# A latents' projection moved into the context's feed-forward stage, and the context's next keys and values behind the latents' one

## What was changed

The latents' output projection runs inside the context's feed-forward stage, before its last step: four PSUM banks of the `wb` group take it (`gemm_late`), VectorE adds it to the latents (`residual_late`) and the latents' norm follows. The latents' columns are made before the last `dn` of that stage. The latents' feed-forward stage comes right behind. The context's residual and norm run while that stage's first step is under way, and the context's columns are made after that step. The context's keys (1 tile) and values (1 tile) come behind the latents' stage, and after the keys VectorE does the latents' norm for the next layer. The gates are loaded in the new order, and `head_bank` takes the other pair of banks (`odd`). The number of weight tiles, matmuls and transposes is the same. The diff, without passages that only pass the new arguments on:

```diff
--- before.py
+++ after.py
@@ -357,7 +357,7 @@
         for layer in (0, 1):
             for n in (1, 2, 3):
                 prm_loads.append([(0, rowb(A[f"l{layer}_ln{n}_g"])), (1, rowb(A[f"l{layer}_ln{n}_b"]))])
-        for cnd, layer, part in ((1, 0, 2), (1, 0, 5), (0, 0, 2), (0, 0, 5), (0, 1, 2), (0, 1, 5)):
+        for cnd, layer, part in ((1, 0, 2), (0, 0, 2), (1, 0, 5), (0, 0, 5), (0, 1, 2), (0, 1, 5)):
             prm_loads.append([(0, gate_of(cnd, layer, part))])
 
         ada = [A["ada_w_2"][i] for i in range(2)]
...
@@ -481,15 +481,17 @@
                     for m in range(1, 5):
                         step(i, m)
                     c.leave(loops)
+                if late is not None:
+                    late()
                 for m in range(1 + 4 * loops, steps):
                     step(0, m)
                 dn(0, 2 * steps)
 
-            def ffn(layer):
+            def ffn(layer, late=None):
                 gu = gu_w[layer].rearrange("k (f n) -> k f n", n=P)
                 dn = dn_w[layer].rearrange("(f p) n -> f p n", p=P)
                 gated(lambda q, f: gu[:, q * 8 + f, :], lambda q, f: gu[:, q * 8 + (f + F_FFN // P), :],
-                      lambda q, f: dn[q * 8 + f], F_FFN // P)
+                      lambda q, f: dn[q * 8 + f], F_FFN // P, late)
 
             def moe(layer):
 
@@ -574,11 +576,10 @@
             gemm(diff_out, 0, D)
             by256(diff_in, D, 2 * D)
             by256(diff_in, 0, D)
+            ffn(0, lambda: gemm(diff_out, 0, D))
             ffn(0)
-            gemm(diff_out, 0, D)
+            cols256(gqa_in, D)
             cols256(gqa_in, D + 256)
-            cols256(gqa_in, D)
-            ffn(0)
             cols256(gqa_in, D + 256)
             cols256(gqa_in, D)
             by256(gqa_in, 0, D)
@@ -721,19 +722,20 @@
                                         x_hi[:, k, :], x_lo[:, k, :], k == 0, k == KC - 1)
                     tile_end(ins)
 
-            def heads_t(k_tiles, q_tiles, wide, turned, at=0):
-
-
-                freed = c.get("wb")
-                pe.wait_ge(y_freed, c.get("y"))
+            def heads_t(k_tiles, q_tiles, wide, turned, at=0, odd=0):
+
+
+                freed, free = c.get("wb"), c.get("y")
 
                 def sums(j):
                     c.add("head")
+                    if j == 0:
+                        pe.wait_ge(y_freed, free)
                     pe.wait_ge(head_copied, c.get("head"))
                     if j >= 2:
                         pe.wait_ge(wb_freed, freed + j - 1)
                     if j < k_tiles:
-                        ins = pe.matmul(head_bank(j, 0), ones[wide][:, :], head_squares[j % 2], start=True, stop=True)
+                        ins = pe.matmul(head_bank(j + odd, 0), ones[wide][:, :], head_squares[j % 2], start=True, stop=True)
                     else:
                         per = 1 if wide else 2
                         own = ones[wide][:, 0:1] if wide else ones[wide][:, 0:P:64]
@@ -762,9 +764,23 @@
                     ins = pe.transpose(bank[:, j * P:(j + 1) * P], src, ident[:, :])
                 ins.then_inc(wb_full, 1)
 
-            def gated(n_f, at=0, between=None):
-                pair = y_wait(2)
+            def gemm_late(groups):
+
+
+                for _ in range(groups):
+                    banks = [wb_wait() for t in range(NT)]
+                    for h in range(2):
+                        hi, lo = tile_wait()
+                        for kk in range(4):
+                            k = 4 * h + kk
+                            for t in range(NT):
+                                ins = parts(banks[t], at_hi[:, k, t * P:(t + 1) * P], at_lo[:, k, t * P:(t + 1) * P],
+                                            hi[:, kk * 512:(kk + 1) * 512], lo[:, kk * 512:(kk + 1) * 512], k == 0, k == KC - 1)
+                        tile_end(ins)
+
+            def gated(n_f, at=0, between=None, late=None, last=None):
                 x_hi, x_lo = ats[at]
+                state = {}
 
                 def gu():
                     bank = wb_wait()
...
@@ -788,7 +807,7 @@
                             for n in range(2):
                                 at = j * D + n * 512
                                 ins = parts(PS[:, 2 * ((pair + n) % 2) + t, :], s_hi, s_lo, hi[:, at:at + 512],
-                                            lo[:, at:at + 512], first and j == 0, last and j == 1)
+                                            lo[:, at:at + 512], first and j == 0, end and j == 1)
                     tile_end(ins)
 
                 steps, loops = steps_of(n_f)
@@ -807,8 +826,12 @@
                     for _ in range(4):
                         step()
                     c.leave(loops)
+                if late is not None:
+                    gemm_late(late)
                 for _ in range(1 + 4 * loops, steps):
                     step()
+                if last is not None:
+                    to_at(last, wait=False)
                 dn(False, True)
 
             def attention(n, s_groups, scores, n_chunks, pv, fill=None):
@@ -935,15 +958,11 @@
                 heads_t(0, 4, 0, True)
                 diff_attention(1)
 
-                gated(F_FFN // P, at=1, between=HL)
-                gemm(1)
-                to_at(V[:, 2:4, :], wait=False)
-                gemm(1)
+                gated(F_FFN // P, at=1, between=HL, late=2, last=HL)
                 at_wait()
+                gated(F_FFN // P, between=V[:, 2:4, :])
+                heads_t(1, 0, 1, False, at=1, odd=1)
                 gemm(1, 256, at=1)
-                heads_t(1, 0, 1, False, at=1)
-                to_at(HL)
-                gated(F_FFN // P)
 
             def cross(layer):
                 if layer == 1:
...
@@ -1454,8 +1473,13 @@
                     assert c.get("split") - before == LOOP_TILES
                     c.leave(loops)
                     c.add("split", LOOP_TILES * (loops - 1))
+                if late is not None:
+                    late()
                 for _ in range(1 + 4 * loops, steps):
                     step()
+                if last is not None:
+                    act.wait_ge(he_ready, c.get("gu"))
+                    last()
                 c.add("tile")
 
             def attention(n, s_groups, nk, kind, scale, o_at=None, evac=None, chunks=None, fill=None):
...
@@ -1664,22 +1688,28 @@
                 to_at(shifts(1, 0, 1), 1)
                 heads_t(0, 4, 0, True)
                 diff_attention(1)
-                gated(F_FFN // P, True)
-                c.add("y", 2)
+                def late():
+
+                    c.add("wb", 4)
+                    tiles(4)
+                    rms()
+                    prm()
+
+                def context_rows():
+
+                    act.wait_ge(he_ready, c.get("gu"))
+                    to_at(shifts(1, 1, 0), 1)
+                    act.wait_ge(wb_freed, c.get("wb"))
+                    prm()
+
+                gated(F_FFN // P, to_at, late, lambda: to_at(shifts(0, 0, 1)))
+                c.add("y", 4)
                 rms(XC)
-                prm()
-                c.add("y", 2)
-                tiles(2)
-                to_at(shifts(1, 1, 0), 1)
-                tiles(2)
+                gated(F_FFN // P, context_rows)
                 rms()
-                prm()
+                heads_t(1, 0, 1, False, odd=1)
                 c.add("y", 1)
                 tiles(1)
-                heads_t(1, 0, 1, False)
-                to_at(shifts(0, 0, 1))
-                c.add("y", 2)
-                gated(F_FFN // P)
 
             def norm():
                 for t in range(NT):
@@ -1796,7 +1826,6 @@
             context_and_latents()
             act.dma_start(TAB[:, :].rearrange("p (t c) -> p t c", t=NT),
                           A["c_ax128"].rearrange("(t p) c -> p t c", p=P)).then_inc(tab_landed, 16)
-            rms()
             to_at(shifts(0, 1, 0))
             c.add("y", 1)
             prm()
@@ -1975,7 +2004,24 @@
                 scale(1)
                 dve.tensor_copy(mv[:, 0, 0:1], mv[:, 0, 1:2]).then_inc(prm_used, 1)
 
-            def residual_gate(per_pair, to_rms=True, rows=X):
+            def residual_late():
+
+
+                prm_wait()
+                for p in range(2):
+                    tiles(2)
+                    part = slice(p * 512, (p + 1) * 512)
+                    for t in range(NT):
+                        gated_rows = QTf[:, (2 * p + t) * 512:(2 * p + t + 1) * 512]
+                        freed(dve.tensor_tensor(gated_rows, bank(), PRM[:, 0, part], ALU.mult))
+                        ins = dve.tensor_tensor(X[:, t, part], X[:, t, part], gated_rows, ALU.add)
+                        if p:
+                            ask(ins)
+                        else:
+                            D1(ins)
+                dve.tensor_copy(mv[:, 0, 0:1], mv[:, 0, 1:2]).then_inc(prm_used, 1)
+
+            def residual_gate(per_pair, to_rms=True, rows=X, scratch=PBf):
 
```

(51 more changed lines are left out.)

## What the kernel has to compute

```python
def rmsnorm(x, g):
    x32 = x.astype(jnp.float32)
    y = x32 * lax.rsqrt(jnp.mean(x32 * x32, axis=-1, keepdims=True) + NORM_EPS)
    return (y * g.astype(jnp.float32)).astype(x.dtype)

def modulate(t, shift, scale):
    return t * (1 + scale) + shift

def swiglu(t, w_gu, w_down):
    gate, up = jnp.split(t @ w_gu, 2, axis=-1)
    return (jax.nn.silu(gate) * up) @ w_down
...
def gqa_attention(h, hc, w_in, w_out, q_norm, k_norm, ctx_out):
...
    q, k, v = project(h)
    qc, kc, vc = project(hc)
...
    keys = jnp.concatenate([kc, k], axis=2)
    vals = jnp.concatenate([vc, v], axis=2)
    y = finish(sweep_query_blocks(lambda qb: attend(qb, keys, vals), q))
...
def second_block(x, c, ctx, c_ctx, ...):
    xc = ctx
...
    for i in range(DEPTH):              # DEPTH = 2
        last = i == DEPTH - 1
...
        h = modulate(rmsnorm(x, norm1_g[i]), sh1, sc1)
        hc = modulate(rmsnorm(xc, norm1_g[i]), csh1, csc1)
...                                     # i = 0: diff_attention, i = 1: gqa_attention
        x = x + g1 * y
        x = x + g2 * swiglu(modulate(rmsnorm(x, norm2_g[i]), sh2, sc2), ffn_w_gu[i], ffn_w_down[i])
        if not last:
            xc = xc + cg1 * yc
            xc = xc + cg2 * swiglu(modulate(rmsnorm(xc, norm2_g[i]), csh2, csc2), ffn_w_gu[i], ffn_w_down[i])
    return x
```

## Baseline

| | |
|---|---|
| median of 3 runs | 2321.1 us (2314.33 to 2323.04) |
| the profiled execution | 2323.68 us, span 2321.9 us |
| mean granted TensorE clock | 0.924 |
| PE busy | 1981.4 us (85%) |
| PEld busy (weight loads, beside PE) | 1490.7 us (64%) |
| DVE busy | 760.8 us (33%) |
| ACT busy | 736.1 us (32%) |
| POOL busy | 1005.7 us (43%) |
| DMA | 477.04 MB, mean 205 GB/s |

### One profiled run, no edit

The page is one execution under the profiler, slowest core; times in us unless marked ns, Lnnn a source line. Parts: engine busy times, 40 slices in busy tenths (PEclk is TensorE's granted clock), DMA queues, the critical chain, the costliest instruction groups (busy, mean ns, idle before and its releaser), DMA issues. The chain is left out here.

```text
span 2321.9 us, 29302 instructions
## 1 busy us (share of the span) xinstructions
PE 1981.4 (85%) x11525; PEld 1490.7 (64%) x11525; DVE 760.8 (33%) x1392; ACT 736.1 (32%) x1024; POOL 1005.7 (43%) x784
## 2 busy tenths in 40 slices
PE   7779878999678886999969897789996998887998
PEld 5456554444346763444448586489986997756997
DVE  3453132111432123111154846841243113453112
ACT  3332221000232330100044544544443444444442
POOL 6226400000344630000066185059885888405896
PEclk9779898999889997999989798899998999998999
DMA  7636748999877657999963053036553665303662
GB/s 256 186 81 205 215 121 346 409 409 409 284 209 225 182 147 243 368 409 409 409 210 127 20 190 108 20 100 191 181 172 108 191 182 186 114 23 104 190 188 91
DMA packets 296005, 477.04 MB, mean 205 GB/s; under 512 B 17786, under 2 KB 197996, under 8 KB 295756
## 3 DMA queue, kind: packets, MB, share of 16 engines
q1 hardware_dynamic: 289260, 458.63, 59.4%
q10 hardware_dynamic: 6624, 16.73, 2.2%
HBM read 474.15 MB, written 1.15 MB: 205 GB/s over the span
## 5 line engine op out<-in xcount | busy, mean ns | idle before, releaser
L604 POOL TENSOR_TENSOR w_lo<-raw,w_hi 128x512 fp32r<-128x512 f32 x780 | 1005.5, 1324 | 1298.0 <-ACT w_hi L1344 1297.9
L668 PE MATMUL PS<-at_hi,w_hi 128*128 128x256 f32 x1680 | 490.2, 292 | 29.6 <-DVE at_lo L1852 15.7
L669 PE MATMUL PS<-at_lo,w_hi 128*128 128x256 f32 x1680 | 483.1, 288 | 0.0
L670 PE MATMUL PS<-at_hi,w_lo 128*128 128x256 f32 x1680 | 482.8, 287 | 0.0
L1344 ACT ACTIVATE w_hi<-raw 128x2048 fp32r<-128x2048 f32 x195 | 371.7, 1909 | 345.7 <-PE PS L670 339.2
L668 PEld LDWEIGHTS PS<-at_hi,w_hi 128*128 128x128 f32 x1680 | 331.0, 197 | 42.2 <-issue 17.0
L669 PEld LDWEIGHTS PS<-at_lo,w_hi 128*128 128x128 f32 x1680 | 330.8, 197 | 3.6 <-issue 2.6
L670 PEld LDWEIGHTS PS<-at_hi,w_lo 128*128 128x128 f32 x1680 | 330.3, 197 | 0.0
L668 PE MATMUL PS<-w_hi,at_hi 128*128 128x512 f32 (+1 forms) x480 | 190.6, 397 | 29.5 <-POOL w_lo L604 7.1
L669 PE MATMUL PS<-w_lo,at_hi 128*128 128x512 f32 (+1 forms) x480 | 187.5, 391 | 0.0
L670 PE MATMUL PS<-w_hi,at_lo 128*128 128x512 f32 (+1 forms) x480 | 186.6, 389 | 0.0
(11 more groups left out here) (298 smaller groups left out, 2364.7 us busy)
## 6 DMA issues: line engine op xcount, KB each, us to landing
raw<-ffn_w_gu SPq DMA_DIRECT2D x132, 512.0 KB, 4.9
raw<-ada_w SPq DMA_DIRECT2D x128, 384.0 KB, 6.2
raw<-l_e_gate SPq DMA_DIRECT2D x80, 512.0 KB, 11.3
raw<-ffn_w_down SPq DMA_DIRECT2D x66, 512.0 KB, 4.0
raw<-l_e_up SPq DMA_DIRECT2D x64, 512.0 KB, 8.4
raw<-l_e_down SPq DMA_DIRECT2D x48, 512.0 KB, 13.7
raw<-diff_w_in SPq DMA_DIRECT2D x48, 512.0 KB, 4.6
H<-l_e_down SPq DMA_DIRECT2D x40, 512.0 KB, 12.7
```

The costliest lines, as they stand in the source:

```text
L604: ins = nc.gpsimd.tensor_tensor(w_lo[:, n % RING, part], raw[:, order_of(n) % RAW, part], w_hi[:, n % RING, part].bitcast(F32), ALU.subtract)
L668: pe.matmul(dst, s_hi, m_hi, start=first, stop=False)
L669: pe.matmul(dst, s_hi, m_lo, start=False, stop=False)
L670: return pe.matmul(dst, s_lo, m_hi, start=False, stop=last)
```

## On the chip

New time over old: 0.9896, so faster.

The changed kernel takes 2293.34 us (median of 6, 2286.21 to 2301.68) against 2317.54 us of the kernel before (median of 6, 2314.33 to 2323.04). The ratio is 0.9896, with a 95% interval of 0.987 to 0.9923. That is 24 us less, 1.0%.

A forecast was written before the change was run, and what follows sets the result against it. TensorE was taken to set the pace inside both feed-forward stages, with waits and slow clock between them. 37 us saved, minus 9 behind the latents' stage and 2 amid the steps, gave 26 us: 2295 us, range 2284 to 2306.

The forecast's parts named there:

- The gap between the stages: Between the context's and latents' feed-forward stages: 65.51 us replaced by 28.5 us of tiles, transposes and last wait, 37 us less.
- the price of a tile: Inside a feed-forward stage: 20 us hold 3.7 weight tiles, so 5.4 us a tile.
- The gap behind the latents' stage: Behind the latents' stage: 19.3 us grows to 28 us, 9 us more, with two tiles running in it.
- Work amid the steps: Inside the feed-forward stages: the norms' work on ScalarE and VectorE can hold up weight splits, 2 us lost.
- The feared other side: Both stages: GpSimd falls behind, starving TensorE some 15 us each; about 2325 us with the longer tail; slower overall: 0.02.

## Afterwards

### Why the prediction came out near the measured time, and what it left out

The prediction was 2295 us, 26 us less than before, and 2293.3 us were measured. Step by step:

**The gap between the stages.** The prediction said that what stood there (65.5 us from the context's last down projection to the latents' first matmul) could be replaced by 28.5 us: four tiles of 5.4 us and the transposes inside the stages, and a last wait of 3 us. The trace shows 23.5 us more in the context's stage, a wait of 2.61 us, and 1.9 us of transposes in the latents' stage, 28.1 us in all. This step held. One reading behind it did not: the price of a tile came from 3.7 tiles in 20 us, while by start times the three tiles of a step take 17.0 us, which is 3.5 in 20 us. The four projection tiles still added 21.6 us: a tile of 24 matmuls of 512 columns takes 5.4 to 5.5 us, one of 48 matmuls of 256 columns 5.8 us. The latents' columns are why the last wait is that small: with their transposes moved behind the last down projection, the gap was 9.7 us and the kernel took 2299.2 us.

**The gap behind the latents' stage.** The prediction put it at 28 us, 9 more than before; it is 28.9 us. That it came so near is owed to the moved wait, which the prediction did not name: with the wait back ahead of the key tile the gap took 32.9 us. The prediction argued with the keys' reciprocal and product standing ahead of the norm on VectorE, and with a value tile at the slow clock. Both are in the trace, as are two more things it did not name. From VectorE's timeline of the changed kernel (start us, us):

```profile
1936.92 3.35 DVE L2124 RECIPROCAL PT<-PT 128x512 f32<-128x512 f32 x1 [4.17 <-ACT PT L1630]
1940.31 0.75 DVE L2140 SCALAR_TENSOR_TENSOR KT<-PS,gains,PT 128x512 f32<-128x512 f32 x1
...
1941.86 0.75 DVE L2068 TENSOR_SCALAR H<-X,mv 128x1024 f32<-128x1024 f32 x1
...
1943.63 0.76 DVE L2083 COPY V<-PS 128x256 f32<-128x256 f32 x2
```

The first half of the norm's rows is ready at 1942.6 us. The value tile, ahead of the transposes in TensorE's order, ends at 1943.0 us. So the norm and that tile end within half a microsecond of each other, and by the trace a quicker reciprocal alone would have gained under a microsecond there (this was not run). TensorE had stood 4.4 us before it, since ScalarE squares the keys only after the norm's sums. The Trainium skill says in "TensorE: Matmul & The Clock Gate", under "Step-by-step: what each phase is for", that only weight loads are pulled ahead and matmuls keep program order. The trace agrees: the transposes start at 1942.87 us, with the end of that tile.

**Work amid the steps.** The prediction allowed 2 us for weight splits held up by the norms. GpSimd did stand idle for 4.33 and 5.00 us while ScalarE was in a norm, but three split tiles were ahead of TensorE, which waited 0.5 us for it. The latents' stage still grew by 4.1 us beyond its 1.9 us of transposes. As much is explained by a wait of 2.7 us for the context's columns after the first step, and the slow clock behind it: 96 matmuls took 13.3 us, in the other steps 11.7 us. The 0.5 us for GpSimd come on top, and the stage opened about 1 us quicker than before, behind a shorter stop. The amount was set too low and its cause was another one.

**What the prediction left out.** It took no account of the wait for the free y banks, which the diff moves from ahead of the first key tile to ahead of the first sums (the column sums of the squared keys). The list of the change's parts does not name it either. The moved wait acts far from the stages too. At the latents' keys TensorE had waited 2.9 us for the context's residual and then opened the tile at the lower clock (granted 0.87 over the first two tiles, 1.00 in the changed kernel). In the kernel before:

```profile
1369.02 0.38 PE L668 MATMUL PS<-at_hi,w_hi 128*128 128x256 f32 x1 [2.86 <-DVE PB L1990]
```

In the changed kernel nothing is idle at that tile, and the stretch around it, from the transposes of the tables to those of the context's rows, takes 48.4 us, not 53.0. With the wait put back ahead of the tile it took 53.0 us again, and the gap behind the latents' stage 32.9 us, not 28.9; the kernel took 2299.6 us.

**The sum.** The parts that the prediction did name came to 23.7 us, not 26: 2 us more amid the steps than allowed, 0.6 us more behind the latents' stage, 0.4 us less for the gap. The 4.6 us at the latents' keys, which it did not name, came on top. That makes 28.3 us by the stretches and 24 us by the medians (2317.5 and 2293.3 us), and the first part of the program varies by 9 us from one profiled execution to another. So the total is closer than the reasoning was, and part of that is luck: the prediction gave the new order all of the gain. The new order without the moved wait took 2299.6 us, 18.6 us less than the 2318.2 us of the kernel before beside it. The feared other side, TensorE starved by GpSimd for some 15 us in each stage, did not come: 0.5 us.

**The main cause.** The measured gain has two parts of about the same size. The first is the place of one wait. The kernel before, with only that wait moved from the first key tile to the first sums, took 2305.4 us, 13.4 us less than before: the key tile needs none of the banks that it waited for. By the profiles it is 14.3 us, 4.6 at the latents' keys and 9.7 from the context's first down projection to the first matmul behind the latents' gap. Of these, 1.2 us stand ahead of the moved wait, in two tiles behind a stop that both kernels have, and are the clock's; 13.1 us are left for the wait. The second part, 14.0 us by the stretches, is the new order on top of it, and it comes only if both streams are moved. With the latents' projection and norm inside the context's stage but the context's norm, values and keys between the stages, the longer of the two stretches took 435.4 us. With the context's norm inside the latents' stage, its keys and values behind it, and the latents' projection between the stages, it took 435.0 us. The old order with the moved wait took 432.1 us, and the changed kernel 418.2 us. The 3 us between either half and the old order are from one profile each. In the old order the streams covered each other between the stages. Whichever one is left there alone stands uncovered: TensorE waits 12.9 us for the context's norm, or 9.0 us for the latents' one, and then 5.3 us for columns. Only when nothing is left between the stages does the gap close, from 65.5 to 2.6 us.

Without the moved wait the new order is worth 19.7 us (441.8 to 422.2 us), since it also takes the key tile out of the gap between the stages, where that wait cost 8.6 us. The two parts overlap, so their separate values (14.3 and 19.7 us) add up to more than the 28.3 us that they give together.

What stays open: how much of the 9.6 us given back behind the latents' stage could be had by squaring the keys before the norm on ScalarE, or by putting the transposes ahead of the value tile. Neither was tried.

### What to carry to other kernels

Put a wait ahead of the first instruction that needs what it waits for, not ahead of the routine: on an engine that works in order, everything behind it pays, here some 13 us for one line. When chains of two independent streams cover each other between two dense stages, moving one of them into a stage uncovers the other; price both halves together, and look for the matmuls that will stand beside each chain afterwards. A dependent chain costs its own length minus the matmuls that are issued between its transposes and its first use; one down projection of 5.7 us took a wait of 8.0 us down to 2.6.

### What the runs showed of the hardware that was not expected

Some stretches of the program repeat to within 0.01 us across the seven kernels (52.97 twice, 48.36 or 48.37 five times, 19.30 or 19.31 three times), while the part ahead of them differs by up to 9 us between profiled executions. An effect of 0.2% was plain in a stretch where the medians of whole executions were too coarse for it. That is not so everywhere: behind the same stop of 3.6 us the same two projection tiles took 13.8 us in the kernel before, at a granted clock of 0.78, and 12.6 us at 0.87 in the one with the wait moved. A stretch read from one profile should be looked through for where its difference stands before it is credited to an edit.

A short stop can cost more than its length. Taking away the wait of 2.86 us at the latents' keys was worth 4.60 us: behind the stop TensorE ran at the lower of its two clock levels, and the first two key tiles took 13.3 us where they take 11.7 us without it. Between the stages the key tile behind the wait of 6.4 us took 8.1 us at a granted clock of 0.70, and 5.9 us at 1.00 without the wait. At the lower level matmuls of 256 columns followed each other at 0.21 us, at the upper one at 0.12 us. The Trainium skill puts the two levels at 1.2 and 2.4 GHz in "TensorE: Matmul & The Clock Gate", under "What's actually happening"; spacings of 0.21 and 0.12 us agree with a clock of half and full. A stop of 1.7 us, ahead of the context stage's second step, had no such cost: the 96 matmuls behind it took 11.8 us at a granted clock of 1.00.
